# A two-layer hybrid decoder trunk on one core: the first token tile of each layer normalised in two halves, with early work reordered

## What was changed

In both layers, tile 0 is scaled in two instructions of 512 columns, each raising `rows_normed`, and TensorE waits for the second only ahead of its fifth transpose. In layer 1, tile 0 is also squared in two halves, the first of which waits for the first row sum only; the mean is then made from two partial sums in one instruction. In layer 0 ScalarE makes the two copies of tile 0 (`norm_h`) apart: the first ahead of the squares of tile 1, the second behind the copy of the second weight half. VectorE's low half of tile 0 goes ahead of the mean of tile 1. `keep_warm` behind the transposes of tile 0 in layer 0 is gone. At the seam, `next_unit_low` goes ahead of the row sums of tile 0.

```diff
             norm_transposes(0, rows_low)
-            if lay == 0:
-                keep_warm(WARM, 5)
-            else:
+            if lay:
@@ norm_transposes
-                pe.wait_ge(rows_normed.h, rows_normed.at(lay, n + 1))
+                pe.wait_ge(rows_normed.h, rows_normed.at(lay, n + 2 if n else 1))
...
                 for k in range(KD):
+                    if n == 0 and k == 4:
+                        pe.wait_ge(rows_normed.h, rows_normed.at(lay, 2))
@@ ScalarE, row_squares
+                elif t == 0:
+                    act.wait_ge(squares_summed.h, squares_summed.at(lay, 0))
+                    for c in range(2):
+                        act.wait_ge(sum_added.h, sum_added.at(lay, c - 7))
+                        last = fn(junk[:, c * 512:(c + 1) * 512], hs[:, 0, c * 512:(c + 1) * 512], ACT.Square, scale=D ** -0.5, accum_out=ss2[:, 0, c:c + 1])
+                    last.then_inc(squares_summed.h, 1)
+                    return
@@ ScalarE, layer 0
                 fn(ringH[:, 0, 0:1024], raw[:, 0, 0:1024], ACT.Copy).then_inc(front_high.h, 1)
+                norm_h(0, (0,))
                 row_squares(1)
-                norm_h(0)
                 act.wait_ge(w_in_slot[0].h, w_in_slot[0].at(0, 16))
                 fn(ringH[:, 0, 1024:2048], raw[:, 0, 1024:2048], ACT.Copy).then_inc(unit_high.h, 1)
+                norm_h(0, (1,))
@@ VectorE, norm_rows
-            v.scalar_tensor_tensor(ut[:, t, :], hs[:, t, :], rstd[:, t:t + 1], g1[:], ALU.mult, ALU.mult).then_inc(rows_normed.h, 1)
+            for cc in (slice(0, 512), slice(512, D)) if t == 0 and lay < L else (slice(0, D),):
+                v.scalar_tensor_tensor(ut[:, t, cc], hs[:, t, cc], rstd[:, t:t + 1], g1[:, cc], ALU.mult, ALU.mult).then_inc(rows_normed.h, 1)
@@ VectorE, mean_square
+            if n == 0 and 0 < lay < L:
+                v.scalar_tensor_tensor(ms[:, 0:1], ss2[:, 0, 0:1], EPS, ss2[:, 0, 1:2], ALU.add, ALU.add).then_inc(mean_ready.h, 1)
+                return
@@ VectorE, layer 0
+        norm_low(0, 0, (0,))
         mean_square(0, 1)
-        norm_low(0, 0, (0,))
         first_rows(0, 1)
@@ VectorE, seam
             hold(dve, win_added, (before + own) * (NP * 8) + 2)
+            if lay + 1 < L:
+                next_unit_low()
             last_row(0)
             last_row(1)
             if lay + 1 < L:
-                next_unit_low()
                 mean_square(lay + 1, 0)
```

More of the change, by code:

```diff
@@ L272, in trunk @@
     h_in = signal("h_in", 16)
-    squares_summed = signal("squares_summed", 4, 1); mean_ready = signal("mean_ready", 4); scale_ready = signal("scale_ready", 4); rows_normed = signal("rows_normed", 4)
+    squares_summed = signal("squares_summed", 4, 1); mean_ready = signal("mean_ready", 4); scale_ready = signal("scale_ready", 4); rows_normed = signal("rows_normed", 5)
     rows_turned = signal("rows_turned", 2 * NT); rows_high = signal("rows_high", 2 * NT); rows_low = signal("rows_low", 2 * NT)
@@ L1177, in copy_out, with norm_h @@
                 fn(dst, n, func).then_inc(bank_freed[q % 2].h, 1)
-            def norm_h(t):
+            def norm_h(t, cs=(0, 1)):
                 b = NORM_BANKS[t]
-                for c in range(2):
+                for c in cs:
                     act.wait_ge(rows_turned.h, rows_turned.at(lay, 2 * t + c + 1))
```

## What the kernel has to compute

```
u = RMSNorm(h); z = u @ W_in
y_i = mixer_i(z)            (gated linear attention, sliding window, block attention, retention)
h = h + (sum_i sigmoid(gate_i) * (y_i @ W_branch_i)) @ W_out
h = h + MoE(RMSNorm(h))     (32 experts, the two best of one group of 8)
```

## Where the time went without the edit

| | us |
|---|---|
| median of three runs | 1412.53 (1412.22 to 1412.79) |
| the profiled execution | 1412.57 |
| its span in the profile | 1410.8 |
| TensorE busy | 1350.2 (96%) |
| GpSimd busy | 487.2 (35%) |
| VectorE busy | 445.7 (32%) |
| ScalarE busy | 443.1 (31%) |

### One profiled run, no edit

How to read it: one execution, slowest core, us unless ns; L and a number is a source line. 1 busy time by engine, 2 the same in 40 slices (tenths; PEclk the granted TensorE clock), 3 DMA queues, 4 the chain that set the end, 5 groups by cost and what they waited for, 6 DMA issues and landing times.

```text
span 1410.8 us, 18760 instructions
## 1 busy us (share of the span) xinstructions
PE 1350.2 (96%) x7496; PEld 932.0 (66%) x7496; DVE 445.7 (32%) x989; ACT 443.1 (31%) x810; POOL 487.2 (35%) x241
## 2 busy tenths in 40 slices
PE   8999999999999998988899999999999999988986
PEld 7888877888887533333388888778888874333333
DVE  3352754110333421111333637430003252211114
ACT  5522476222232211111253326752223321111112
POOL 3634323565650111111044443336566401111101
PEclk9999999999999999999999999999999999999999
DMA  8422222234288999999972142123334889999997
GB/s 276 168 90 90 75 76 75 76 111 158 88 274 318 377 417 419 419 420 415 399 260 91 60 126 76 59 71 96 116 131 150 276 326 408 419 420 420 419 414 294
DMA packets 136339, 330.60 MB, mean 234 GB/s; under 512 B 16631, under 2 KB 98631, under 8 KB 113723
## 3 DMA queue, kind: packets, MB, share of 16 engines
q1 hardware_dynamic: 127610, 313.68, 59.3%
q0 software_dynamic: 8640, 15.69, 2.9%
HBM read 311.56 MB, written 33.55 MB: 245 GB/s over the span
## 4 chain that ended last, share of the span: by engine, by line
PE 80%; DMA 12%; DVE 2%; SPq 2%; ACT 2%; issue 1%; DVEq 0%; POOLq 0%; POOL 0%; ACTq 0%
PE ps L595 18%; PE ps L596 18%; PE ps L597 17%; PE ps L1017 15%; DMA w<-in_w 11%; SPq L488 2%; DMA yb<-y_dram 1%; PE ps L813 1%; PE ps L820 1%; PE ps L1009 1%; PE ps L799 1%; PE ps L1029 1%; PE ps L910 1%; PE ps L632 1%; PE ps L762 1%
## 5 line engine op out<-in xcount | busy, mean ns | idle before, releaser
L595 PE MATMUL ps<-uH,ringH 128*128 128x512 f32 x704 | 275.5, 391 | 0.0
L596 PE MATMUL ps<-uL,ringH 128*128 128x512 f32 x704 | 274.1, 389 | 0.0
L597 PE MATMUL ps<-uH,ringL 128*128 128x512 f32 x704 | 274.0, 389 | 0.0
L1017 PE MATMUL ps<-w,xT 128*64 128x512 f32 x1024 | 228.1, 596 | 12.0 <-DMA w<-in_w 11.3
L1017 PEld LDWEIGHTS ps<-w,xT 128*64 128x64 f32 x1024 | 76.8, 138 | 156.0 <-issue 148.7
L1465 POOL TENSOR_TENSOR ringL<-raw,ringH 128x2048 fp32r<-128x2048 f32 x28 | 128.7, 4605 | 83.6 <-ACT ringH L1169 83.6
L1017 PE MATMUL ps<-w,hT 128*64 128x512 f32 x512 | 125.2, 634 | 31.1 <-DMA w<-in_w 18.8
L597 PEld LDWEIGHTS ps<-uH,ringL 128*128 128x128 f32 x704 | 132.1, 188 | 27.9
L595 PEld LDWEIGHTS ps<-uH,ringH 128*128 128x128 f32 x704 | 132.1, 188 | 27.8
L596 PEld LDWEIGHTS ps<-uL,ringH 128*128 128x128 f32 x704 | 132.2, 188 | 26.8
L1513 POOL TENSOR_TENSOR ringL<-raw,ringH 128x2048 fp32r<-128x2048 f32 x32 | 147.6, 4611 | 4.8 <-ACT ringH L1317 4.8
(11 more groups left out here) (293 smaller groups left out, 1936.8 us busy)
## 6 DMA issues: line engine op xcount, KB each, us to landing
w<-in_w SPq DMA_DIRECT2D x176, 1024.0 KB, 18.1
raw<-in_w_in SPq DMA_DIRECT2D x53, 1024.0 KB, 5.3
w<-in_w SPq DMA_DIRECT2D x32, 512.0 KB, 18.6
raw<-in_w_out SPq DMA_DIRECT2D x8, 1024.0 KB, 5.2
yb<-y_dram SPq DMA_DIRECT2D x8, 1024.0 KB, 16.1
braw<-in_w_branch SPq DMA_DIRECT2D x24, 256.0 KB, 4.5
h_dram<-hs SPq DMA_DIRECT2D x2, 2048.0 KB, 11.2
y_dram<-attT SPq DMA_DIRECT2D x8, 512.0 KB, 9.1
```

Source lines behind the costliest of these rows:

```text
L595: mm(o, h, rh, start=first, stop=False)
L596: mm(o, h, rl_, start=False, stop=False)
L597: return mm(o, l, rh, start=False, stop=last)
L1017: ins = mm(o[r], lhs[:, r], rhs[x], start=first, stop=last, skip_group_check=True)
```

## On the chip

Change in run time: +0.19%.

The change runs at 1415.62 us (median of 20 runs, 1413.39 to 1418.07) against 1412.81 for the kernel before beside it (20 runs, 1411.76 to 1414.01): ratio 1.0019, interval 1.0013 to 1.0025. That is 2.8 us more, with an interval of 1.8 to 3.5 us; 1.97 were predicted. It is a small loss, at the edge of what a measurement of this kernel tells from no change.

What follows compares the result with a forecast made beforehand. The prediction took TensorE to bound the kernel, with 80% of the chain of waits, so only its standstills at start and seam counted. 0.67 + 1.30 = 1.97 on 1412.57 us gave 1414.5, range 1412.6 to 1415.9.

Steps and rivals of the forecast that it cites:

- The start, +0.67: Start of layer 0: GpSimd's subtraction held beside VectorE's scaling of tile 1, so TensorE goes on 0.67 us later.
- The seam, +1.30: Seam of the layers: VectorE's low half, held beside GpSimd's subtraction, delays the row sums; transposes end 1.30 us later.
- The prediction's 0.7 for the halves: Seam: halves save 0.3 us between last row sum and mean, 0.4 between scaling and last transpose.
- Rule against row: Both places: documented rule implies no hold for plain two-tensor operations; a 4.18 us trace row shows one; sum follows row.
- Rival 1: Both places: no hold between VectorE and GpSimd; start -0.23, seam +0.4, total 1412.7 us; chance 0.12.
- Rival 2: Start: GpSimd's subtraction gets in before VectorE's scaling of tile 1; +1.95 instead of 0.67, total 1415.8 us; chance 0.09.
- Rival 4: Seam: low half done before 698.0 and halves overlap; seam -0.7, start -0.2, total 1411.6 us; chance 0.05.
- Three warm-up products and one more ScalarE instruction have no other place on the path: Whole path: removing three warm-up products and adding one ScalarE instruction add no further term to the sum.
- worth nothing: Start: removing warm-up products lets TensorE begin tile 0 earlier, but it still waits for GpSimd's low half; no gain.
- rival 3: Start: without the warm-up products TensorE stays at 1.2 GHz for the next 24 products; +2.9, total 1417.4 us; chance 0.04.
- The sum: Both places: 0.67 and 1.30 give 1.97 us on the profiled 1412.57, so 1414.5 us.

Runs made afterwards that it cites:

- e1: Kernel before with only VectorE's low half of the next unit moved ahead of the seam's row sums; measured +3.26 us, ratio 1.0025 against the kernel before.
- e3: The change with ScalarE's and VectorE's order at the start of layer 0 as before; measured +2.07 us, ratio 1.0011 against the kernel before.
- e4: The change with both reorderings undone, leaving the halves and the missing warm-up products; measured -0.79 us, ratio 0.9995 against the kernel before.
- e8: e4 with the three warm-up products kept, so only tile 0 in halves is left; measured -0.71 us, ratio 0.9996 against the kernel before.
- e11: e1 with eight products nobody reads in the seam's gap; measured +2.19 us, ratio 1.0015 against the kernel before.
- e12: e8 with VectorE's low half put ahead of its wait for the windows and register work; 1410.77 us against 1411.92 for the kernel before, ratio 0.9994.
- e6: The change with the three warm-up products at the start put back; measured +1.91 us, ratio 1.0011 against the kernel before.
- e10: The change with the three start products put back and five unread products in the seam; measured +2.22 us, ratio 1.0014 against the kernel before.
- e9: The change itself run again, unaltered, as control in a later batch; measured +3.02 us, ratio 1.0027 against the kernel before.
- e5: The change with five unread products ahead of tile 0's transposes at the seam; measured +2.09 us, ratio 1.0016 against the kernel before.
- e7: The change with GpSimd's half at the seam waiting until VectorE's low half is done; measured +1.26 us, ratio 1.0008 against the kernel before.

## Review

### Why the prediction was right, and where it was not

- **The start, +0.67.** Right in mechanism and size (+0.63 in each of the change's traces). GpSimd's subtraction lasted 3.34, held behind VectorE's scaling, and took 2.37 or 2.38 in the kernels with the old order (e1, e3, e4, e8, e11, e12).
- **The seam, +1.30.** Right in mechanism and size (+1.27), confirmed from both sides: the move alone gives +1.92 (e1), the rest without it saves 0.46 (e4, e8), and 1.92 - 0.46 is 1.46, somewhat over the 1.27 since in the change the halves save the full 0.65, their low half being out of the way. The prediction's 0.7 for the halves holds there, and was too much only for the case in which the low half stays put.
- **Rule against row.** The prediction went by the row of 4.18 us, not by the rule that names VectorE's two-port modes alone (the Trainium skill, Advanced Engine Details and Errata, VectorE Performance Modes). The measurement decided for the row. Rival 1, built on no hold, is refuted: at both places and in every trace in which a VectorE operation with two SBUF tensors met GpSimd's subtraction, one of them was held, and row sums with one operand in PSUM were not (1.27 to 1.33 for two, everywhere). The Trainium skill's GPSIMD Engine Reference, Key points, which adds instructions with two SBUF inputs, agrees with the 2.11, the 3.34 and the 2.97.
- **Rival 2** needed GpSimd to come first at the start. VectorE led by 0.17 in every trace that has the new order, so it didn't happen. **Rival 4** needed an idle VectorE at the seam; it takes e12's edit to get one.
- **"Three warm-up products and one more ScalarE instruction have no other place on the path", and the removal "worth nothing"**: this is the step that missed, with rival 3. The products were free only because GpSimd's hold covers them: without them TensorE was at 1.2 GHz through the first twelve products in all seven traces that lack them; with them it had 2.4 GHz from the first of the twelve in before and e8, from the fourth in e1, and from about the eighth in e6, e10, e11 and e12. In e3, where no hold covers it, the place is 0.35 longer than before, and 0.86 longer than in e8. In e9 it lasted three products longer, past GpSimd's hold, for 0.38; that is rival 3's mechanism, at an eighth of its price. The prediction had priced the clock only as one event at one place, +2.9 with a chance of 0.04. Beside these smaller delays came one that it didn't have: a fall at the seam in one of the two profiled executions of the change, for 1.7 us. A long stand alone doesn't bring it: e3, e6 and e9 stood 1.78 or 1.79 there and e1 2.65, and none fell.
- **The sum.** The path's 1.90 (0.63 + 1.27) lies within the measured 1.8 to 3.5, so the sum is not refuted. That the time of 1415.62 lies inside the stated range is in part luck: the range went up to 1415.9 for rival 2, which didn't happen, and the 0.9 us beyond the path had no term. The change twice, and e1, came out 0.7 to 1.3 us above what their traces explain, the others 0.5 below to 0.45 above.
- **The clock over many runs.** The surplus goes with the mean granted clock of a run. Of the 20 runs of the change, the ten at 0.987 or 0.988 took 1416.20 on average, 3.4 above the median of before, and the six at 0.990 or more 1414.39, 1.6 above it. (In the 94 runs of the kernel before beside the experiments, the same split gives 1412.95 and 1412.22.) The low clock is also more frequent in the kernels that have a surplus: 0.988 or less in 10 of 20 runs of the change, in 4 of 7 in e9 and in 7 of 10 in e1, against 22 of 94 of the kernel before (10 of 29 beside e9, 8 of 32 beside e1) and 12 of 110 in the other ten experiments. This speaks for TensorE's clock as the main part of the surplus; directly shown it is for 1.7 and 1.6 us in one trace of the change and for 0.38 in the other. What brings the low clock is open. The long stand at the seam alone isn't enough, as e3 and e6 have it too and came out with 1 and 2 such runs of 11; in e1, with the longest stand, it may be, since eight products in it (e11) left 1 of 11. But in e1's own trace 0.9 us were lost ahead of the seam. The medians of e5, e6, e10 and e11 have intervals that overlap with those of the runs they are set against. How the surplus divides between the start, the seam and the expert phases stays open.

### What to carry to other kernels

Before an operation with two SBUF tensors is moved on VectorE, look at what GpSimd does at the new place: side by side, one of the two waits for the other, and it pays to let that one wait which nobody waits for (GpSimd in e12). Free time on an engine is only free where its sequencer gets there; here the move behind a wait and register work made the seam 1.92 longer (e1), and the move ahead of them 0.22 shorter by the trace (e12 against e8). Warm-up products that seem free to remove may only be covered by another wait; try their removal with that wait gone.

### What the runs showed of the hardware

- The hold goes both ways and takes whole operations: VectorE's subtraction of 128x1024 took 2.11 instead of 1.22 when GpSimd was first, GpSimd's 3.34 or 2.97 instead of 2.37 when VectorE was. Even an operation of one column took 0.52 instead of 0.16, and ended with GpSimd's subtraction (702.46 and 702.45, e7).
- In each of the seven traces without the three products the first twelve products started at 0.21 apiece, though the granted clock of that stretch reads 1.00; the durations tell, the reading doesn't. With the three products it was 0.12 from the first, the fourth or about the eighth on.
- A fall to 1.2 GHz is not a property of a kernel alone: two executions of the change with equal waits at both places differed by 4.2 us, and 1.7 us of it were seven operations at the seam.
